# A decoder layer's attention: VectorE's preparation moved inside the slots, and a later wait for the first scores

**Trace summary.** One profiled execution on the slowest core, in us unless ns is written; L12 is line 12 of the kernel. 1 busy time (PEld: TensorE's weight loads), 2 busy tenths in 40 slices (PEclk: granted clock), 3 DMA queues, 4 the chain that ended last, 5 costly groups with the idle time before them and its releaser, 6 DMA issues.

```text
span 1804.5 us, 30840 instructions
## 1 busy us (share of the span) xinstructions
PE 1741.8 (97%) x11774; PEld 1457.5 (81%) x11774; DVE 628.7 (35%) x1258; ACT 312.2 (17%) x624; POOL 113.1 (6%) x155
## 2 busy tenths in 40 slices
PE   7999999889999999999999999998799999999996
PEld 6888888658887888888888888876688878888885
DVE  3111226768672131112211112567766630311113
ACT  2111003442102301110011100144310022011100
POOL 0000000215001000000000000011410000000000
PEclk9999999999999999999999999999988999999998
DMA  5444643750368333352354356347303682343432
GB/s 203 181 142 181 212 152 121 231 207 33 126 231 293 127 131 148 139 200 106 138 185 159 139 207 224 121 136 229 148 4 146 238 298 94 144 158 139 181 128 88
DMA packets 66320, 291.91 MB, mean 162 GB/s; under 512 B 8241, under 2 KB 35058, under 8 KB 37538
## 3 DMA queue, kind: packets, MB, share of 16 engines
q1 hardware_dynamic: 56594, 234.28, 36.1%
q0 software_dynamic: 9472, 54.49, 8.3%
q10 hardware_dynamic: 144, 1.67, 0.2%
HBM read 281.81 MB, written 8.59 MB: 161 GB/s over the span
## 4 chain that ended last, share of the span: by engine, by line
PE 91%; DVE 4%; ACT 1%; issue 1%; POOL 1%; DMA 1%; DVEq 0%; SPq 0%; POOLq 0%; ACTq 0%
PE bank L379 87%; PE bank L900 3%; DVE arena L1551 1%; PE bank L382 1%; ACT arena L1291 1%; DMA ring_a<-in_ffn_gu 1%; POOL arena L534 1%; DVE arena L1566 1%; DVE sq L1682 0%; DVE arena L1563 0%; POOL arena L540 0%; POOL arena L541 0%; DMA page_table<-in_page_table 0%; PE bank L889 0%; DVE small L1551 0%
## 5 line engine op out<-in xcount | busy, mean ns | idle before, releaser
L379 PE MATMUL bank<-hT,ring_a 128*128 128x264 f32 x2816 | 630.1, 387 | 10.6 <-DVE hT L1555 9.7
L379 PEld LDWEIGHTS bank<-hT,ring_a 128*128 128x128 f32 x2816 | 535.8, 190 | 103.6 <-DVE hT L1555 9.7
L379 PE MATMUL bank<-arena,ring_b 128*128 128x264 f32 x1408 | 313.9, 386 | 0.0
L379 PEld LDWEIGHTS bank<-arena,ring_b 128*128 128x128 f32 x1408 | 267.5, 190 | 45.8
L379 PE MATMUL bank<-arena 64*64 64x64 f32 (+5 forms) x3568 | 183.0, 264 | 11.5 <-DVE arena L1563 4.6
L379 PE MATMUL bank<-hT,ring_c 128*128 128x264 f32 x768 | 180.0, 394 | 0.0
L379 PEld LDWEIGHTS bank<-arena 64*64 64x64 f32 (+3 forms) x3568 | 143.8, 131 | 43.5 <-issue 31.1
L379 PE MATMUL bank<-arena,ring_c 128*128 128x264 f32 (+1 forms) x768 | 174.0, 385 | 1.2 <-ACT arena L1291 1.2
L379 PEld LDWEIGHTS bank<-hT,ring_c 128*128 128x128 f32 x768 | 148.2, 194 | 28.7 <-issue 2.1
L379 PEld LDWEIGHTS bank<-arena,ring_c 128*128 128x128 f32 x768 | 144.9, 190 | 28.5 <-issue 5.0
L1291 ACT ACTIVATE arena<-bank 128x512 f32<-128x512 f32 (+7 forms) x218 | 94.9, 435 | 240.8 <-PE bank L379 219.7
(11 more groups left out here) (153 smaller groups left out, 1092.0 us busy)
## 6 DMA issues: line engine op xcount, KB each, us to landing
ring_a<-in_ffn_gu SPq DMA_DIRECT2D x88, 1024.0 KB, 4.8
ring_c<-in_blocks SPq DMA_DIRECT2D x56, 1024.0 KB, 4.8
ring_b<-in_ffn_down SPq DMA_DIRECT2D x32, 1408.0 KB, 6.1
arena<-in_pages SPq DMA_DIRECT2D x112, 144.0 KB, 3.4
arena<-in_mem_k POOLq DMA_DIRECT2D x8, 1024.0 KB, 7.9
arena<-in_mem_v POOLq DMA_DIRECT2D x8, 1024.0 KB, 5.9
ring_c<-in_pages SPq DMA_DIRECT2D x48, 144.0 KB, 3.3
ring_a<-in_pages SPq DMA_DIRECT2D x48, 144.0 KB, 3.4
```

What stands on the lines that cost most here:

```text
L379: return nc.tensor.matmul(out, lhsT, rhs, start=start, stop=stop)
```

**Starting point.**

- time, median of 3: 1807.75 us (1807.64 to 1808.72)
- the profiled execution's own time: 1806.07 us
- its span: 1804.5 us
- PE busy: 1741.8 us (97%)
- DVE busy: 628.7 us (35%)
- ACT busy: 312.2 us (17%)
- POOL busy: 113.1 us (6%)
- chain that ended last, shares by engine: PE 91%, DVE 4%, ACT 1%, issue 1%, POOL 1%, DMA 1%
- mean granted TensorE clock: 0.983 of full

**Reference program.**

```python
s = einsum('bqhc,bkc->bhqk', q_lat, c_kv) + einsum('bqhr,bkr->bhqk', q_rope, k_rope)
pr = softmax(s * MLA_SCALE)          # prompt: causal, 256 keys; sample: 2048 paged keys + 1 new
o = einsum('bhqk,bkc->bqhc', pr, c_kv)
# RWKV preparation
kk = heads(k * k_k); kk = kk / max(norm(kk), 1e-12)
k = k * (1 + (a - 1) * k_a)
b = kk * a                           # and running sums of the log decay
```

**Modification.** The wait of TensorE for `qs_out` moves from the head of slot 0 to behind the first four matmuls of the first sample's scores, which read only the latent queries. On VectorE, `sums(3)` and the four `w1` terms leave the head of slot 0 and are spread over slots 3, 4 and 5; the reciprocals move from behind the normalisation to ahead of it, behind the copy of the sample's weights; in slot 0 that copy goes ahead of the prompt's row maxima; the second decay difference goes from slot 5 to slot 6.

```diff
+FIRST = 1
@@ TensorE, scores(b)
                     for g in range(4):
                         mm(bank[0][32 * g:32 * g + H, 0:512], queries(SEQ + b, qlat),
                            pages(b, g)[:, :, 0:CL], True, False)
+                    if b == 0:
+                        pe.wait_ge(*signal("qs_out").at(1))
@@ TensorE, ahead of the slots
-                pe.wait_ge(*signal("qs_out").at(1))
                 pe.wait_ge(*signal("qlat_out").at(H))
@@ VectorE, ahead of the slots
                 sums(2)
-                sums(3)
-                dve.wait_ge(*signal("iclr_ready").at(1))
-                for j in range(NJ):
-                    ts(w1[:, j, :], iclr[:, j, :], -1.0, ALU.add, v("k_a", j), ALU.mult)
@@ VectorE, the pieces
-                def prepare(m):
+                def decays(T):
+
+                    cols = slice(T * P, T * P + P)
+                    tt(dex[:, :, cols], cum[:, :, cols], logw[:, :, cols], ALU.subtract, "decays")
+
+                def between(m):
 
                     if m < NJ - 1:
                         inverse(m + 1)
+                    if m == 3:
+                        dve.wait_ge(*signal("iclr_ready").at(1))
+                    if m in (3, 4):
+                        for j in (2 * m - 6, 2 * m - 5):
+                            ts(w1[:, j, :], iclr[:, j, :], -1.0, ALU.add, v("k_a", j), ALU.mult)
+                    if m == 5:
+                        sums(3)
+
+                def prepare(m):
+
...
                     if m == 5:
                         dve.wait_ge(*signal("pv_ready").at(5))
-                        for T in range(2):
-                            cols = slice(T * P, T * P + P)
-                            tt(dex[:, :, cols], cum[:, :, cols], logw[:, :, cols], ALU.subtract, "decays")
+                        decays(0)
                     if m == 6:
+                        decays(1)
...
@@ VectorE, slot m
-                    if m < units:
+                    if FIRST <= m < units:
                         row_maxima(m)
...
                              "pt_out")
+                    if m < min(units, FIRST):
+                        row_maxima(m)
+                    between(m)
                     if m < units:
                         normalise(m)
                     prepare(m)
```

**Forecast.** Slots 0 to 2 were taken as bound by a round trip between TensorE, VectorE and ScalarE, with VectorE the slow member. Gains of 3.2 us a layer, 6.4 us for two, led to 1801.4 us, range 1797 to 1805.

**Outcome.** The edit saved 0.6% of the run time.

In the first set of executions, 18 of each kernel, the changed kernel took 1793.98 us in the median (1784.88 to 1812.67) and the kernel before 1807.7 us (1793.63 to 1820.83). The ratio of the two is 0.994 with a 95% interval of 0.9914 to 0.9966. The forecast was 1801.4 us with a range of 1797 to 1805. (The ratios compare undisturbed executions only; the means over many executions further down count all of them.)

A forecast was written before the change was run, and what follows sets the result against it.

The forecast's parts named there:

- The gain of 6.4 us for two layers: Slots of both layers: the whole change saves 3.2 us a layer, 6.4 us for two.
- the forecast's 3.2 for a layer: One layer's slots: savings in slots 0, 1 and 6 together come to 3.2 us.
- Slot 0: the first maximum 2.0 us earlier: Slot 0: four matmuls fill TensorE's idle time, w1 terms leave; the first maximum starts about 2.0 us earlier.
- Slots 0 and 1: the reciprocal hidden in the wait for exponentials, 1.9 us: Slots 0 and 1: the 1.80 us reciprocal runs inside VectorE's 1.95 us wait; second maximum about 1.9 us earlier.
- Slot 1's second reciprocal, 0.8 us more: Slot 1: the second reciprocal hides likewise, but TensorE's work soon ends last; about 0.8 us more.
- Slots 3 to 5 give nothing: Slots 3 to 5: the added w1 terms and sum fit into waits, so no gain there.
- Slot 6: 0.5 us sooner, perhaps with the clock kept at full, worth 1.4 us more a layer: Slot 6: decay difference behind the maximum, 0.5 us sooner; a shorter gap keeping full clock would add 1.4 us a layer.
- The rival, a rhythm that lowers the clock: Further slots: lower granted clock, some 1.6 us a slot; four per layer cost 12.8 us, 1814 us; chance of slower 0.03.

**Why the prediction was right in its gain and wrong in its time.**

- **The main cause of the measured outcome** is in two parts. About 5 to 7 us are the change's, and they come with the reciprocals moved into VectorE's waits: with them moved alone, span times mean granted clock fell from 1774.1 to 1769.0 us, the value of the whole change (1769.0 us over 42 executions against 1774.2 us over 64 of the kernel before); with everything else moved and the reciprocals left behind the normalisation, it stayed at 1773.8 us. With the reciprocals alone the first layer's slots took 2.95 us less: 1.48 us by the maximum of slot 6, and as much again behind it, where TensorE's clock no longer fell. The remaining 7 to 9 us of the 13.7 us between the medians (13.7 less 5 to 7) are put down to the granted clock that these executions drew. The changed kernel's mean clock was 0.9864 in them, and 0.9821 and 0.9843 in two later sets on two chips, in which its medians were 1801.9 and 1801.1 us; the median of the kernel before came out at 1798.5, 1808.1 and 1800.5 us in later sets. For the kernel before, the clocks of the first set are not known but for one execution, so its share of the 7 to 9 us is argued from the times.
- **The step that failed** was to take one level for the time and to put the granted clock that an execution draws at nothing beyond 4 us to either side. The forecast took 1807.75 us, the median of three executions within 1.1 us of each other, and subtracted the gain. The 18 executions of the kernel before came to that median again (1807.7 us), but the 18 of the changed kernel, at their higher mean clock, came out 7.4 us below the forecast. The 64 executions of the kernel before with a recorded clock run from 1793.7 to 1821.1 us and average 1804.5 us, the 42 of the changed kernel average 1798.3 us. A block of 176 unchanged matmuls took 13.73 us at full clock and 23.66 us when nearly all of it ran at half clock; one such stretch is wider than the range was to either side.
- **The gain of 6.4 us for two layers** held in size. The means differ by 6.2 us, the products of span and clock by 5.2 us. Of executions with the same recorded mean clock, the five of the changed kernel and the fifteen of the kernel before at 0.989 have spans of 1788.7 and 1794.9 us on average, 6.2 us apart; at the seven other clocks that both show, with fewer executions, it is 4.0 to 7.3 us. In the trace the first layer's slots, each with one short fall of the clock within, went from 64.21 to 60.72 us. These 3.49 us are close to the forecast's 3.2 for a layer partly by luck: 2.73 us stood at slot 6's maximum, and 0.76 us came from the fall of the clock that moved out of slot 6, which the 3.2 did not count.
- **Slot 0: the first maximum 2.0 us earlier.** Measured 2.04 us (2.18 instead of 4.22 us behind the copy of the rotary queries). But it is worth nothing by itself: with all of the change but the reciprocals, the first maximum came as early, and the second no earlier (11.88 us against 11.89). The forecast said that most of it would be lost again on the prompt's side; all of it was.
- **Slots 0 and 1: the reciprocal hidden in the wait for exponentials, 1.9 us.** Measured 1.85 us; with the reciprocals moved alone, 1.67 us.
- **Slot 1's second reciprocal, 0.8 us more.** The fourth maximum came 2.96 us earlier in all (23.67 instead of 26.63 us behind the copy), where the forecast had 2.7.
- **Slots 3 to 5 give nothing.** They gave back 0.6 us: the lead was 2.96 us at slot 3's maximum and 2.34 us at slot 5's (38.25 instead of 40.59 us). A new gap of 0.31 us stands in slot 3, in which the value products wait for ScalarE's copy of the transposed weights; that it is the reason was not tried by itself.
- **Slot 6: 0.5 us sooner, perhaps with the clock kept at full, worth 1.4 us more a layer.** The gap of TensorE shrank by 0.49 us, from 1.93 to 1.44, and the lead at the maximum grew by 0.39 us, to 2.73. The clock kept at full through slot 6, in six layers of three profiled executions, where it was 0.80 behind the maximum in four layers of two profiled executions of the kernel before. From slot 6's maximum to slot 7's this gave 0.76 us, as a decay difference of 0.69 us now stands between them; with the reciprocals moved alone, and no decay difference there, it gave 1.48 us. The reason given, the shorter gap, is not shown: with the reciprocals alone the gap was 1.83 us and the clock kept at full as well. The fall came later, in slot 7, to 0.59 over 4.2 us, and cost nothing there: both kernels took 7.75 us from slot 7's maximum to the reciprocal that ends the softmax.
- **The rival, a rhythm that lowers the clock,** did not come about for this change (mean clock 0.9846 against 0.9841). It did for a kernel with 3.6 us more VectorE work behind each of the first three normalisations: mean clock 0.9723, and 1.8% slower (ratio of times 1.0177, 1.0122 to 1.0233).

**What to carry to other kernels.**

Where an engine waits for another's result in each round, put its work for later into that wait, and check which of the two engines ends the round: an earlier start of the round is lost if the same engine is late again at its end. Before a forecast gives a time, see how far the old kernel's own times spread over many executions; three within a thousandth of each other say little if an execution can draw a lower clock for 24 us. Compare two kernels by stretches of equal clock, or by span times mean granted clock over many executions, and read the product with care where TensorE waits.

**What the runs showed of the hardware.**

A low clock lasted 24 us while TensorE was busy without a gap in the records: 1337 to 1361 us in the kernel before, busy 24.00 of 24.00 us at 0.50 of full, on matmuls of 64 rows. The same block ran at full clock in the first layer of that execution, behind the same wait of half a microsecond. What decides which of the two happens isn't settled by these runs.

The Trainium skill, TensorE: Matmul & The Clock Gate, section What's actually happening, says that the gate's observation runs freely and does not start anew with a kernel. That would let two executions of one program differ; the runs here show that they differ (1793.7 to 1821.1 us), and no run here shows the reason.

Another order of the same work, with all of the change but the reciprocals, drew a mean clock of 0.9883 and a spread of 5.4 us over 12 executions, where the kernel before spread over 27 us. The order of the work can matter for the clock, in a way that was not foreseen here.

Where a fall of the clock lies can decide what it costs. Behind slot 6's maximum, where VectorE waits for TensorE's scores, a stretch with the clock at 0.80 took 8.50 us and one at full clock 7.02 us, with the same work. Behind slot 7's maximum, a stretch at full clock and one at 0.78 both took 7.75 us.
